# Expert weights fetched through two DMA queues, sync engine and ScalarE in turn, instead of one

**Profiler page.** How to read it: one execution, slowest core, us unless ns; L and a number is a source line. 1 busy time by engine, 2 the same in 40 slices (tenths; PEclk the granted TensorE clock), 3 DMA queues, 4 the chain that set the end, 5 groups by cost and what they waited for, 6 DMA issues and landing times.

```text
span 1968.8 us, 27431 instructions
## 1 busy us (share of the span) xinstructions
PE 1662.1 (84%) x12096; PEld 1078.5 (55%) x12096; DVE 613.2 (31%) x1033; ACT 307.8 (16%) x609; POOL 25.9 (1%) x22
## 2 busy tenths in 40 slices
PE   7999999999999999999999966676766666566667
PEld 4988966898799548899885422222222222222222
DVE  2866631465555553366763100000000000000001
ACT  2141413342211122321421000000000000000001
POOL 2000001000000000000100000000000000000000
PEclk9999999999999999999999988887778787878889
DMA  8632280444295225403569999999999999999998
GB/s 313 250 139 87 86 299 15 158 174 159 85 336 171 74 101 203 136 2 83 185 235 380 429 436 426 436 428 435 429 435 429 433 433 429 434 429 435 427 436 336
DMA packets 109574, 558.61 MB, mean 284 GB/s; under 512 B 14312, under 2 KB 49197, under 8 KB 95789
## 3 DMA queue, kind: packets, MB, share of 16 engines
q1 hardware_dynamic: 108857, 556.09, 70.2%
q10 hardware_dynamic: 628, 1.20, 0.2%
HBM read 556.22 MB, written 1.05 MB: 283 GB/s over the span
## 4 chain that ended last, share of the span: by engine, by line
PE 62%; DMA 35%; ACT 1%; DVE 1%; issue 1%; DVEq 0%; SPq 0%; ACTq 0%
DMA ring<-in_w_exp_up 17%; DMA ring<-in_w_exp_down 16%; PE ps L992 9%; PE ps L393 9%; PE ps L2603 7%; PE ps L4398 6%; PE ps L565 4%; PE ps L4350 4%; PE ps L606 4%; PE ps L2849 3%; PE ps L878 2%; PE ps L3428 1%; PE ps L707 1%; DMA ring<-in_w_ada 1%; PE ps L989 1%
## 5 line engine op out<-in xcount | busy, mean ns | idle before, releaser
L4398 PE MATMUL ps<-ring,xn 128*32 128x512 f32 x1984 | 306.4, 772 | 169.3 <-DMA ring<-in_w_exp_up 114.6
L4398 PEld LDWEIGHTS ps<-ring,xn 128*32 128x32 f32 x1984 | 71.0, 136 | 362.6 <-issue 181.7
L4350 PE MATMUL ps<-ring,hT 128*32 128x512 f32 x960 | 146.2, 762 | 104.2 <-DMA ring<-in_w_exp_down 103.8
L4519 DVE TENSOR_TENSOR hT<-hT,ps 128x512 f32<-128x512 f32 x16 | 11.0, 688 | 563.8 <-PE ps L4398 563.8
L393 PE MATMUL ps<-hT,ring 128*128 128x256 f32 x752 | 163.9, 379 | 0.8 <-issue 0.8
L393 PEld LDWEIGHTS ps<-hT,ring 128*128 128x128 f32 x752 | 142.5, 190 | 21.6 <-issue 2.3
L4350 PEld LDWEIGHTS ps<-ring,hT 128*32 128x32 f32 x960 | 34.2, 135 | 205.3 <-DMA ring<-in_w_exp_down 119.1
L4211 PEld LDWEIGHTS ps<-xn,xs 128*128 128x128 f32 x512 | 62.3, 192 | 55.7 <-issue 55.1
L4523 DVE COPY xn<-ps 128x512 f32<-128x512 f32 x16 | 11.1, 691 | 239.9 <-PE ps L4350 239.9
L992 PE MATMUL ps<-hT,ring 128*128 128x128 f32 x672 | 83.2, 278 | 1.2 <-ACT tok L1082 0.8
L992 PEld LDWEIGHTS ps<-hT,ring 128*128 128x128 f32 x672 | 78.3, 192 | 5.1 <-issue 4.9
(11 more groups left out here) (644 smaller groups left out, 2075.8 us busy)
## 6 DMA issues: line engine op xcount, KB each, us to landing
ring<-in_w_exp_gate SPq DMA_DIRECT2D x28, 4096.0 KB, 23.5
ring<-in_w_exp_up SPq DMA_DIRECT2D x28, 4096.0 KB, 25.3
ring<-in_w_exp_down SPq DMA_DIRECT2D x27, 4096.0 KB, 23.4
ring<-in_w_in SPq DMA_DIRECT2D x27, 2048.0 KB, 8.0
ring<-in_w_ffn_in SPq DMA_DIRECT2D x11, 2048.0 KB, 9.1
ring<-in_w_exp_gate SPq DMA_DIRECT2D x7, 2048.0 KB, 10.4
ring<-in_w_ffn_out SPq DMA_DIRECT2D x5, 2048.0 KB, 14.5
ring<-in_w_exp_up SPq DMA_DIRECT2D x5, 2048.0 KB, 12.6
```

The lines of the kernel that those rows point to most:

```text
L4350: last = nc.tensor.matmul(k.ps[32 * i:32 * i + 32, Y + h, :], act_t[:, i, j, :], down_row(e, 2 * GATES + j, i, opening)[:, h * BANK:(h + 1 ...
L4398: last = nc.tensor.matmul(hidden_block(j, bank), xe[:, 2 * n + cc, :], hidden_columns(slot(e, q, EFF, opening)[:, cc, :], j), start=n == 0 ...
```

**Old kernel.**

- time, median of 3 runs (lowest to highest): 1970.09 us (1969.4 to 1974.19)
- the profiled execution's own time: 1970.56 us
- its span in the trace: 1968.8 us
- PE busy: 1662.1 us (84%)
- ACT busy: 307.8 us (16%)
- DMA queue q1: 556.09 MB, 70.2% of 16 engines' span
- chain that ended last: PE 62%, DMA 35%

**Computes.**

```python
def expert_choice_ffn(h, w_router, w_gate, w_up, w_down):
    b, s, d = h.shape
    cap = EC_CAPACITY * s // N_EXPERTS          # 32 tokens per expert
    affinity = jax.nn.softmax((h @ w_router).astype(jnp.float32), axis=-1)
    top_val, top_idx = lax.top_k(affinity.transpose(0, 2, 1), cap)
    xe = jax.vmap(lambda hb, ib: hb[ib])(h, top_idx)
    act = jax.nn.silu(jnp.einsum('becd,edf->becf', xe, w_gate)) * jnp.einsum('becd,edf->becf', xe, w_up)
    ye = jnp.einsum('becf,efd->becd', act, w_down) * top_val[..., None].astype(h.dtype)
    return jax.vmap(lambda yb, ib: jnp.zeros((s, d), yb.dtype).at[ib.reshape(-1)].add(yb.reshape(-1, d)))(ye, top_idx)
```

**Change tried.** From the third expert on, the pairs that begin at tiles 0, 4 and 8 are still issued by the sync engine. Those that begin at tiles 2, 6 and 10 are issued by ScalarE, from its own queue, at fixed places between its three instructions: tile 6 before `gate`, tile 10 between `gate` and `down`, tile 2 of the next expert between `down` and `result`. Each issue first waits for the release of its slots, as before. In the last expert the sync engine issues the pairs at 0, 4 and 8 and the single tiles 10 and 11, ScalarE the pairs at 2 and 6. Sizes, slots, counts of semaphores and the work of TensorE are the same.

```diff
-    def load_pair(sp, e, q, at, by):
+    def load_pair(engine, e, q, at, by):
         for n in range(2):
-            wait_released(sp, by, at + n)
-            sp.sem_inc(refills, 1)
+            wait_released(engine, by, at + n)
+            engine.sem_inc(refills, 1)
         u = ring_slot(at)
-        sp.dma_start(k.ring[:, u * SLOT:(u + 2) * SLOT], pairs[q // 2](e)).then_inc(k.w_landed[u], 16)
+        engine.dma_start(k.ring[:, u * SLOT:(u + 2) * SLOT], pairs[q // 2](e)).then_inc(k.w_landed[u], 16)
@@ sync engine
         with sp.Fori(1, EXP - 2) as e:
-            for q in range(0, n_tiles, 2):
+            for q in range(0, n_tiles, 4):
                 load_pair(sp, e + 1, q, n_tiles - later + q, e)
-        for q in range(0, n_tiles - 2, 2):
+        for q in range(0, n_tiles, 4):
             load_pair(sp, EXP - 1, q, n_tiles - later + q, EXP - 2)
@@ ScalarE
+        def load_second(q, e):
+            load_pair(act, e + 1, q, n_tiles - later + q, e)
         gate(0, True)
         down(0)
         result(0, True)
         gate(1)
         down(1)
+        load_second(2, 1)
         result(1)
-        with act.Fori(2, EXP) as e:
+        with act.Fori(2, EXP - 2) as e:
+            load_second(6, e - 1)
             gate(e)
+            load_second(10, e - 1)
             down(e)
+            load_second(2, e)
             result(e)
+        e = EXP - 2
+        load_second(6, e - 1)
+        gate(e)
+        load_second(10, e - 1)
+        down(e)
+        load_second(2, e)
+        result(e)
+        load_second(6, e)
+        gate(EXP - 1)
+        down(EXP - 1)
+        result(EXP - 1)
```

**Effect.** Run time stayed within half a per cent, up by 0.28%.

The kernel with two queues takes 1976.08 us (median of 7 runs, 1974.55 to 1977.75), against 1969.98 us for the kernel before (7 runs, 1968.32 to 1974.19). The ratio is 1.0028, with a 95% interval of 1.0019 to 1.0037: 3.7 to 7.3 us slower. The profiled execution took 1974.55 us, the shortest of the seven, with a span of 1972.8 us; 4.0 us more than the span before.

A forecast was written before the change was run, and what follows sets the result against it. The transfers themselves, not their issue, were taken as the bound. Landings 4.85 us late less a 1.50 us wait left at most about 3.4 us; about 2.5 us was expected, giving 1972.6 us, range 1968 to 1979.

The forecast's parts named there:

- a rate lost to interleaving: Two interleaved queues lower the transfer rate, giving 1978 us; chance of slower by over 0.3%: 0.22.
- The transfers bound the stage, and the rate stays: Where the change acts, DMA engines are busy throughout at 431 and 434 GB/s; the change removes no bytes, adds no slot.
- The issue costs nothing: In the pair stream, the 0.33 us issue instruction is hidden, as another pair is always queued when one is released.
- Two queues share by halves: Two queues probably share the DMA engines, each pair moving at half the rate for about 19.4 us.
- Landings keep their spacing, each 4.85 us late: Pairs still land 9.7 us apart, each about 4.85 us later than in one queue; costs nothing over the middle experts.
- At most 3.4 us reach the end: In the last expert, 4.85 us of lateness less a 1.50 us DMA wait leaves at most about 3.4 us.
- The other side: Interleaving hides packet gaps, raising the rate 1% from 1130 us on: saves 8 us, 1962 us; faster by over 0.3%: 0.10.

**Why the forecast of a small loss at the end was right, and where its sizes were off.**

The forecast was 1972.6 us, no change or a small loss, in a range of 1968 to 1979 us; measured were 1976.08 us against 1969.98 us. The direction, the place and the cause came out as forecast. The size did not: the sum allowed a loss of 3.4 us at the most, so 1973.5 us, and 5.5 us were lost by the ratio (3.7 to 7.3). That the measured time still lies in the range is luck in part, since the forecast named only one way beyond 1973.5 us, 1978 us for a rate lost to interleaving, and no rate was lost.

**The main cause.** With pairs in two queues, a pair needed sooner shares the DMA engines with a pair needed later, and lands late. In the last expert the lateness can't be made up, because TensorE works from its fourth pair (tiles 6 and 7) on with hardly a gap until the end. In the trace, tile 6 started 5.07 us later (1942.29 us against 1937.22) and the last products 4.02 us later, which is the difference of the spans (1972.8 against 1968.8 us). With only the last expert's weights put back into one queue the kernel took 1970.24 us, as before the change (ratio 1.0000, 0.9991 to 1.0009). With one queue everywhere but for a single pair of the last expert (tiles 6 and 7, issued by ScalarE) it took 1979.47 us against 1970.27.

**The transfers bound the stage, and the rate stays.** This step held. Before and after, the DMA engines are busy 1.00 to 1.01 of a 58 us window and move 431 to 434 GB/s. The Trainium skill, page "DMA: Bandwidth & Descriptors", section "Issuing engines are not separate DMA queues", states that transfers issued by different engines run on the same 16 DMA engines and interleave; these rows agree.

**The issue costs nothing.** Held within the noise. With all pairs issued by ScalarE and none by the sync engine, and the first of them held back until the sync engine's queue was nearly empty, the kernel took 1971.57 us (ratio 1.0006, 0.9997 to 1.0015). In the kernel with the change the pair at tile 6 was issued 6.7 us later than before, but only because its slots came free later: ScalarE issued it 0.14 us after TensorE's last product on them, as the sync engine had done after 0.13 us. Without the wait for the sync engine's queue the kernel with everything on ScalarE took 1977.14 us, but the loss lay in one place, where two queues were in flight: TensorE waited 11.04 and 6.13 us for the last tiles of expert 1, and the DMA share fell to 0.85 and 0.67 in two windows of 10 us.

**Two queues share by halves.** That they share held; the halves are not shown. With the single moved pair (tiles 6 and 7), tile 4 started at 1937.86 us instead of 1927.51 and tile 8 at 1955.94 instead of 1947.02. This shows that the moved pair's whole transfer, 9.7 us, went ahead of a pair issued before it, and would be the same under any split that completes it first. Two other landings suggest that ScalarE's queue had less than half. In that kernel tile 2 landed at 1920.96 us, where an even share from the moved pair's issue on gives 1924.1 (part of the difference may be the start-up of the moved transfer). In the kernel with the change the pair at tile 6 landed 21.8 us after the one ahead of it in ScalarE's queue (1942.29 against 1920.46 us), where half the rate gives 19.4 us, and the sync engine's queue was never empty meanwhile. The Trainium skill, page "DMA: Bandwidth & Descriptors", section "Queues, rings and completion order", states that each DMA engine serves the queues in turn, packet by packet. That two queues' pairs moved at once agrees, and no run here looks at single packets.

**Landings keep their spacing, each 4.85 us late.** This failed. Four pairs of a middle expert came 8.4, 8.6 and 12.1 us apart where one queue gave 9.7. Over the 13 shared experts ahead of the last this cost nothing, as the kernel with only the last expert put back into one queue shows (1970.24 us). The DMA engines stayed full: share 1.00 and 432 GB/s over 1166 to 1864 us, before and after.

**At most 3.4 us reach the end.** The term was mis-sized. It was 4.85 us of lateness less the 1.50 us that TensorE waited for the transfer of tile 8. The lateness was 5.07 us by the clock of the two traces. But the execution after was 1.10 us ahead when the stream of pairs began (first pair of expert 2 issued at 1123.72 us against 1124.82), so the lateness that the change made was 6.17 us. The gap that could take it up was only 1.05 us: ScalarE's copy ended at 1945.91 us (1945.33 + 0.58), and after the change TensorE followed such a copy 0.06 us after its end (1951.04 against 1950.98), so 0.46 of the 1.50 us was a wait for ScalarE that would stay. 5.07 - 1.05 = 4.02, the difference of the spans, and 6.17 - 1.05 = 5.12 is the change's own cost in that execution. So the bound of 3.4 us was too low by both of its terms, the lateness too small and the gap too large, and the point forecast took only 2.5 us of it.

**What stays open.** The medians differ by 6.1 us, the two profiled executions by 4.0. Of this gap 1.1 us is the earlier start of the stream in the profiled one, the shortest of seven. The last microsecond is open: whether the others had a later fourth pair, or a wait long enough for the clock to fall, no trace here shows. With only the last expert's pairs at tiles 2 and 6 issued by ScalarE, the fourth pair came after a wait of 8.19 us and its first 16 products took 3.64 us instead of 1.92, which is a way to such an excess. Why the lateness was 6.17 us and not 4.85 is open too; a smaller share for ScalarE's queue would do it.

**The other side.** A rate 1% higher, for 1962 us, did not come about: the rate was the same, and the last bytes arrived only 1 us or so earlier, in an execution whose stream of pairs began 1.1 us earlier as well.

**What to carry to other kernels.**

Where the DMA engines are already full, as here, a second queue adds no rate and takes away the order: a transfer needed later steals time from the one needed now. Look for this where slack runs out, at the last transfers of a stream and where one queue hands over to another, and keep those in one queue. When a wait is counted as slack, look for what would end next if it were gone; here a third of a 1.50 us wait belonged to another engine. And before two traces are compared at their end, compare them where the changed stage begins: here 1.1 us of the cost was hidden by an earlier start.

**What the runs showed of the hardware that was not expected.**

A single 4.2 MB pair on a second queue cost 9.2 us of a 1970 us kernel (1979.47 against 1970.27), as much as the time that its own transfer takes at the full rate (9.7 us).

In the last expert the first 16 products of a tile took 3.47 to 3.64 us behind waits of 3.04 to 11.51 us, and 1.92 us behind waits of 0.44 to 2.26 us. The granted clock of such a stretch in the kernel with the single moved pair was 0.50 (1937.9 to 1941.5 us, the 1.2 GHz level), and 1.00 (2.4 GHz) in 1943.5 to 1945.2 us, after TensorE had been at work again. So a pair that lands late costs up to 1.7 us beside its lateness, if its products were at full clock before.

DMA engines that are full on the whole can be starved by order alone. In the kernel that began expert 2 in the other queue too early, TensorE waited 11.04 and 6.13 us for tiles that had been issued first, no slot came free meanwhile, and the share fell to 0.85 and then to 0.67 in two windows of 10 us. Between 1160 and 1162 us it was 0.00.
